# Gate rows of the second block by a DMA through DRAM instead of by products with ones

## The chip, the cores and the metric

The kernel runs on one core of a Trainium2 chip. The metric is the device time of one execution in microseconds (us), taken as the median of several runs. Its matrix work runs on TensorE (PE); VectorE (DVE) and ScalarE (ACT) prepare operands and take results out of PSUM; SyncE (SP) issues the weight loads.

## The reference

Two transformer-like blocks run one after the other, each of two layers, on 256 tokens of width 1024, in float32. The change lies in the second block, whose layers are (cut to what matters):

```python
sh1, sc1, gt1, sh2, sc2, gt2 = jnp.split(mod, N_MOD, axis=-1)      # mod = silu(c) @ w_mod + b_mod, one row of 1024 each
h = modulate(x, g_norm1[l], sh1, sc1)
z = h @ w_in[l]
...
x = x + gt1 * merge_branches(z, y_conv, y_four, y_attn, w_conv_out[l], w_four_out[l], w_attn_out[l], w_o[l])
x = x + gt2 * sq_relu_mlp(modulate(x, g_norm2[l], sh2, sc2), w_ff1[l], w_ff2[l])
```

`gt1` and `gt2` are the two gate rows: 1024 numbers, the same for all tokens, by which the output of the merge and of the MLP is multiplied before it is added to the residual. A second stream of 256 context tokens passes through the first of these layers in the same way, with its own gates. So there are three passes with two gate rows each: context in layer 0, tokens in layer 0, tokens in layer 1.

## The kernel before

**Precision and chunks.** Each float32 weight matrix is loaded in chunks of 1 MB into one of six buffers (`RAW`). ACT rounds a chunk into its high part (`HI`, line 713), DVE subtracts to get the low part (`LO`, line 1274), in place of the raw data. A product is then three matmuls: high by high, high by low, low by high. SP issues the load of chunk c when PE has used chunk c-6 (`load`, line 639); ACT and DVE split a chunk about three chunks before PE needs it (`ahead`). The order on every engine is the order of the program; each engine runs its own list and waits on semaphores.

**A pass of block 2.** The tokens are split in two tiles of 128 (t = 0, 1). After the input projection, the branches and attention, the end of a pass runs:

- *merge* (`merge_tile`, lines 2519 to 2539, on PE; `merge_step`, lines 1807 and 1810, on DVE): six products per tile, multiplied with the branch gates and summed into `M2` (`M` in the profile). PE does steps 0 to 3 of tile 0, steps 0 to 3 of tile 1, then steps 4 and 5 of tile 0, step 4 of tile 1, and only then turns `M2` of tile 0 (`tile_transposes`, line 2569), for which it waits until DVE has summed it; step 5 of tile 1 comes behind. Steps 4 and 5 read the attention output, split by ACT (`AHL`, line 713) and DVE (line 1971).
- *output* (`output_tile`, lines 2555 to 2557; `output_step`, lines 1824 and 1826 on DVE): the product with `w_o`, times the gate row `GTB`, added to the residual.
- *norm and turn* (`tile_squares` on ACT, `tile_norm` line 1872 on DVE, `last_transposes` line 2579 on PE): the residual of tile 1 is complete only after the last output product, so PE waits there for a chain DVE, ACT, DVE, GpSimd, DVE that makes `YN`. Fillers stand in this place: the modulation product of a later stage (`mod_chunk`, line 2205; not in the third pass) and `idle_products` (line 2008), whose results are thrown away.
- *MLP* (`mlp`), at whose end DVE multiplies by the second gate row, in the same `GTB` (lines 1361 and 1381).

**The gate rows.** The gates come out of the modulation as columns: `MOD` holds gate k*128+p in partition p, column k. What DVE needs is the row of 1024 in each of the 128 partitions. `gate_diagonals` (ACT, line 1050) makes eight diagonal matrices, 128x128 each (`DGA` or `DGB`); `gate_rows` on PE (line 2515) multiplies a matrix of ones by them, two products of 512 columns in plain float32; `gate_rows` on ACT (line 1057) copies the two PSUM banks into `GTB`, the first row with the factor 0.5. The first row product stands between step 3 of tile 1 and step 4 of tile 0 of the merge, the second between the fillers and `last_transposes`. `s_dgb`, `s_gt` and `s_gtc` tie the three together; PE waits once more on `s_gtc` in the MLP before the banks are used again.

Of the kernel before, what the change touches and what calls it, by code (L numbers as in the profile page):

```python
# [8 lines left out]
F32 = mybir.dt.float32  # L9
# [6 lines left out]
P = 128  # L16
D = 1024
# [214 lines left out]
def build(nc, a, out):  # L232

    with ExitStack() as ctx:
# [62 lines left out]
        NM2 = sb("NM2", [P, QH, 2])  # L297
        SM2 = sb("SM2", [P, QH, 2])
        RN2 = sb("RN2", [P, QH, 2])
        PMB = sb("PMB", [P, 2, 512])  # L300
# [30 lines left out]
        TM = sb("TM", [P, 2, 512], F32, at_pt)  # L331
        DGB = sb("DGB", [P, 8, P], F32, at_z)
        at_end = at[0]
# [8 lines left out]
        SD = sb("SD", [P, 2, S], F32, at_qt2)  # L342
        DGA = sb("DGA", [P, 8, P], F32, at_pm)
        CXP = sb("CXP", [P, 2, S + 2])
# [139 lines left out]
        s_tv = sem("tile_scaled_by_vector")  # L484
        s_dgb = sem("gate_diagonals")
        s_gt = sem("gate_rows")
        s_gtc = sem("gate_rows_copied")

# [128 lines left out]
        def _(sp):  # L617
# [39 lines left out]
            for l in range(DEPTH):  # L657
                for k, (src, kt, n) in enumerate(chunks1(l)):
# [7 lines left out]
                    if c == LAYERS[-1].c_mlp:  # L666

                        sp.wait_ge(s_src, SRC1 * l + 3)
                        sp.wait_ge(s_mcol, LAYERS[l].m_o.set + 1)
                        sp.dma_start(CTX[:, :, :], a["ctx_2"][0].rearrange("(t p) d -> p t d", p=P)).then_inc(s_ctx, 16)  # L670
            for q in PASSES:
                for k, (src, kt, n) in enumerate(chunks2(q)):
                    c = q.c - q.mini + k
                    load(c, src, kt, n)
            sp.wait_ge(s_out, 48)
# [35 lines left out]
        def _(act):  # L711
# [333 lines left out]

            def gate_diagonals(q, n, dg):

                act.wait_ge(s_modc, 12 * q.layer + 6 * n + 6)
                for k in range(8):
                    last = nc.scalar.activation(dg[:, k, :], IDM, ACT.Identity,  # L1050
                                                scale=MOD[:, q.layer, M_GT[n] + k, q.stream:q.stream + 1])
                last.then_inc(s_dgb, 1)

            def gate_rows(n, banks, factor):
                act.wait_ge(s_gt, n + 1)
                for j in range(2):
                    last = nc.scalar.activation(GTB[:, 512 * j:512 * j + 512], PS[:, banks[j], :], ACT.Identity,
                                                scale=factor)
                last.then_inc(s_gtc, 1)

# [43 lines left out]
            for q in PASSES:  # L1104
# [51 lines left out]
                for k in range(19):  # L1156
# [48 lines left out]
                    if k >= 8 and k % 2 == 0:  # L1205

                        j = k // 2 - 4
                        act.wait_ge(s_used, q.ck(k) + 1 + HL_N)
                        for t in range(NT):
                            last = nc.scalar.activation(GA[:, t, 512 * j:512 * j + 512],  # L1210
                                                        PS[:, t + (2 if k == 10 else 0), :], ACT.Tanh, scale=0.5)
                        last.then_inc(s_gfree, 1)
                    if k >= 11:
                        pair(pair_of(k))
# [5 lines left out]
                cast(AH[:, 4:8, :], YT[:, :, :]).then_inc(s_ath, 1)  # L1220
                gate_diagonals(q, 0, DGA)
                ahead(q.ck(20))
                ahead(q.ck(21))
                gate_rows(2 * q.p, (2, 5), 0.5)
                merged_high(q, 0)
# [3 lines left out]
                act.wait_ge(s_scl, 2 * q.layer + 2)  # L1229
                gate_diagonals(q, 1, DGB)  # L1230
                tile_squares(q, 0, R)
# [4 lines left out]
                last_high(q, *norm_scale(q, 1, q.stream))  # L1236
                gate_rows(2 * q.p + 1, (2, 3), 1.0)
                split(q.c_mlp + 2 + q.m_mlp.n)
# [16 lines left out]
        def _(dve):  # L1255
# [618 lines left out]
            for q in PASSES:  # L1874
# [108 lines left out]
                merged_low(q, 1)  # L1983
                dve.wait_ge(s_gtc, 2 * q.p + 1)
                output_step(q, 0, 0, R)
# [10 lines left out]
                mlp(q.mlp, q.c_mlp, q.u + 3, q.m_mlp)  # L1996
                dve.wait_ge(s_gtc, 2 * q.p + 2)
                add_group(q.c_mlp + 30 + q.m_mlp.n, 0, R, GTB, g0 + 9)
# [3 lines left out]
        def _(pe):  # L2002
# [226 lines left out]
            def mlp(q, c, u, m, ts, free=None, tiles=None):  # L2229
# [4 lines left out]
                for i in range(4):  # L2234
                    for j in range(2 if free and i == 0 else 0, 4):
# [10 lines left out]
                        if i == 0 and j == 2:  # L2246
                            mod_done(m)
                    if i == 0 and q >= DEPTH:

                        pe.wait_ge(s_gtc, 2 * (q - DEPTH) + 2)  # L2250
                    for j in range(4):
# [257 lines left out]

            def gate_rows(n, banks):  # L2510

                pe.wait_ge(s_dgb, n + 1)
                dg = DGB if n % 2 else DGA
                for j in range(2):
                    last = mm(PS[:, banks[j], :], ONES, dg[:, 4 * j:4 * j + 4, :].rearrange("p k n -> p (k n)"),
                              start=True, stop=True)
                last.then_inc(s_gt, 1)

            def merge_tile(q, t, n):
# [63 lines left out]
            for q in PASSES:  # L2583
# [126 lines left out]
                pe.wait_ge(s_oe2, 4 * q.p + 4 + 1)  # L2710
                gate_rows(2 * q.p, (2, 5))
                pe.wait_ge(s_atl, q.p + 1)
# [23 lines left out]
                pe.wait_ge(s_mf, 16 * q.p + 15)  # L2736
                gate_rows(2 * q.p + 1, (2, 3))
                if q.mini:
# [31 lines left out]
```

## Time and profile before

| what | value |
|---|---|
| time of the runs | 1768.95 us median of 3 (1768.64 to 1770.02) |
| the profiled execution: its own time, its span | 1768.58 us, 1766.8 us |
| busy: PE, DVE, ACT | 1745.3, 1150.9, 942.9 us |
| granted clock of TensorE, mean | 1.000 |
| share of 16 DMA engines used by the queue of the loads | 57.5% |

The span goes from the first to the last instruction that the profiler saw; 1.8 us of the execution lie around it. PE is busy 99% of the span, but its matmuls overlap in the records: a matmul of 512 columns is shown with 0.39 us and starts 0.23 us after the one before it. What an instruction costs PE is read from starts, not from durations. A plain float32 product of 512 columns stands as two records, so the four records of line 2515 at one place are the two products of one gate row.

### The profile page before, as it was taken

What the parts mean: (1) busy time and instruction counts of PE and PEld (TensorE: products, weight loads), DVE (VectorE), ACT (ScalarE), POOL (GpSimd) and SP (SyncE); (2) the same over time, 40 slices, a digit from 0 to 9 for tenths busy, and PEclk for the clock granted to TensorE, in tenths of its full rate; (3) what the DMA queues carried; (4) which work ended last, traced back from release to release, by engine and by line L of the source; (5) the groups of instructions that cost most, each with busy time, mean ns of one, the idle gap of its engine ahead of it and who ended that gap; (6) DMA issues with size and microseconds to landing.
All of it is one profiled execution on the core that took longest, in us unless ns stands there. A gap on an engine that the chain in (4) does not pass through costs nothing.

```text
span 1766.8 us, 23841 instructions
## 1 busy us (share of the span) xinstructions
PE 1745.3 (99%) x9834; PEld 1443.9 (82%) x9834; DVE 1150.9 (65%) x1376; ACT 942.9 (53%) x1269; POOL 46.8 (3%) x36
## 2 busy tenths in 40 slices
PE   8999999999999999999999999999999999999999
PEld 7868888886888888678888887778888886778887
DVE  6986555698656554586556754687566665776555
ACT  6555444565545444655445545656455546654443
POOL 0200000020000000000000000000000000000000
PEclk9999999999999999999999999999999999999999
DMA  8475555747555575745555556456555756345552
GB/s 299 148 260 172 191 191 193 250 151 267 188 191 191 188 262 168 274 148 190 197 191 191 187 170 227 154 165 217 191 190 191 239 167 224 122 155 182 192 192 78
DMA packets 226035, 342.06 MB, mean 194 GB/s; under 512 B 7716, under 2 KB 116616, under 8 KB 225928
## 3 DMA queue, kind: packets, MB, share of 16 engines
q1 hardware_dynamic: 225096, 339.27, 57.5%
q8 instruction: 78, 1.28, 0.3%
q10 hardware_dynamic: 832, 1.28, 0.2%
q14 instruction: 29, 0.24, 0.0%
HBM read 339.48 MB, written 1.05 MB: 193 GB/s over the span
## 4 chain that ended last, share of the span: by engine, by line
PE 85%; DVE 8%; ACT 3%; issue 2%; SPq 1%; DMA 1%; POOL 0%; POOLq 0%; ACTq 0%; DVEq 0%
PE PS L2169 14%; PE PS L2113 14%; PE PS L2114 14%; PE PS L2115 14%; PE PS L2173 8%; DVE LO L1274 3%; PE PS L2158 2%; PE PS L2160 2%; PE PS L2159 2%; ACT HI L713 1%; PE PS L2205 1%; PE PS L2557 1%; PE PS L2555 1%; PE PS L2556 1%; PE PS L2595 1%
## 5 line engine op out<-in xcount | busy, mean ns | idle before, releaser
L1274 DVE TENSOR_TENSOR LO<-RAW,HI 128x2048 fp32r<-128x2048 f32 x271 | 617.7, 2290 | 295.8 <-ACT HI L713 295.0
L713 ACT CAST HI<-RAW 128x2048 fp32r<-128x2048 f32 (+1 forms) x273 | 518.3, 1905 | 160.7 <-PE PS L2115 119.7
L2169 PE MATMUL PS<-AHL,HI 128*128 128x512 f32 x1120 | 267.0, 390 | 0.0
L2113 PE MATMUL PS<-HI,HIDH 128*128 128x512 f32 x640 | 250.1, 391 | 0.0
L2114 PE MATMUL PS<-LO,HIDH 128*128 128x512 f32 x640 | 249.3, 389 | 0.0
L2115 PE MATMUL PS<-HI,HIDL 128*128 128x512 f32 x640 | 249.1, 389 | 0.0
L2169 PEld LDWEIGHTS PS<-AHL,HI 128*128 128x128 f32 x1120 | 206.8, 188 | 40.7
L2113 PE MATMUL PS<-HI,AHL 128*128 128x512 f32 (+2 forms) x640 | 232.0, 362 | 1.4 <-DVE AHL L1308 1.4
L2115 PE MATMUL PS<-HI,AHL 128*128 128x512 f32 (+2 forms) x640 | 227.3, 355 | 0.0
L2114 PE MATMUL PS<-LO,AHL 128*128 128x512 f32 (+2 forms) x640 | 227.2, 355 | 0.0
L713 ACT COPY U<-PS 128x512 f32<-128x512 f32 x70 | 41.1, 587 | 253.5 <-PE PS L2173 253.5
L2173 PEld LDWEIGHTS PS<-AHL,LO 128*128 128x128 f32 x1120 | 143.6, 191 | 5.5
L2173 PE MATMUL PS<-AHL,LO 128*128 128x256 f32 x1120 | 145.3, 283 | 0.0
L2115 PEld LDWEIGHTS PS<-HI,HIDL 128*128 128x128 f32 x640 | 120.1, 188 | 25.3
L2113 PEld LDWEIGHTS PS<-HI,HIDH 128*128 128x128 f32 x640 | 120.3, 188 | 24.2
L2114 PEld LDWEIGHTS PS<-LO,HIDH 128*128 128x128 f32 x640 | 120.3, 188 | 23.9
L2113 PEld LDWEIGHTS PS<-HI,AHL 128*128 128x128 f32 x640 | 121.0, 189 | 22.1 <-issue 5.8
L2115 PEld LDWEIGHTS PS<-HI,AHL 128*128 128x128 f32 x640 | 120.8, 189 | 17.3
L2114 PEld LDWEIGHTS PS<-LO,AHL 128*128 128x128 f32 x640 | 121.0, 189 | 16.4 <-issue 0.5
L1433 DVE TENSOR_TENSOR U<-U,PS 128x512 f32<-128x512 f32 x70 | 48.1, 688 | 130.2 <-ACT U L713 123.8
L2158 PE MATMUL PS<-AHL,HI 128*128 128x256 f32 x304 | 87.1, 287 | 2.0 <-DVE AHL L1331 1.3
L2160 PE MATMUL PS<-AHL,LO 128*128 128x256 f32 x304 | 86.0, 283 | 0.0
(348 smaller groups left out, 2241.8 us busy)
## 6 DMA issues: line engine op xcount, KB each, us to landing
RAW<-in_w_ff SPq DMA_DIRECT2D x96, 1024.0 KB, 5.3
RAW<-in_w_in SPq DMA_DIRECT2D x78, 1024.0 KB, 5.2
RAW<-in_w_mod SPq DMA_DIRECT2D x48, 1024.0 KB, 5.1
RAW<-in_w_up SPq DMA_DIRECT2D x32, 1024.0 KB, 5.3
RAW<-in_w_down SPq DMA_DIRECT2D x32, 1024.0 KB, 5.0
RAW<-in_w_o SPq DMA_DIRECT2D x12, 1024.0 KB, 5.0
RAW<-in_w_out SPq DMA_DIRECT2D x8, 1024.0 KB, 6.4
RAW<-in_w_attn_out SPq DMA_DIRECT2D x6, 1024.0 KB, 5.1
```

Of the source, the lines that this page charges most:

```text
L713: return nc.scalar.copy(dst, src)
L1274: tt(LO[:, c % RAW_N, 0:n], RAW[:, c % RAW_N, 0:n], HI[:, NTH[c] % HL_N, 0:n].bitcast(F32), ALU.subtract).then_inc(s_lo, 1)
L1433: tt(up, up, PS[:, b:b + 2, 256:512], ALU.add).then_inc(s_ufree, 1)
L2113: mm(o, th, hi[:, j, :], start=first and j == 0, stop=False)
L2114: mm(o, th, lo[:, j, :], start=False, stop=False)
L2115: ins = mm(o, tl, hi[:, j, :], start=False, stop=last and j == kt - 1)
L2158: mm(o, wh, ah[:, j, :], start=j == 0, stop=False)
L2159: mm(o, wh, al[:, j, :], start=False, stop=False)
L2160: ins = mm(o, wl, ah[:, j, :], start=False, stop=j == KT - 1)
L2169: mm(PS[:, b + q, :], hi[:, j, 128 * q:128 * q + 128], AHL[:, j, :, :].rearrange("p a n -> p (a n)"), start=j == 0, stop=False)
L2173: ins = mm(PS[:, b + q, 0:256], lo[:, j, 128 * q:128 * q + 128], AH[:, j, :], start=False, stop=j == KT - 1)
L2205: last = mm(PS[32 * k:32 * k + 32, bank, :], C32[:, 4 * (j % 2) + k, at:at + 32], RAW[:, c % RAW_N, 512 * k:512 * k + 512], start=j == 0, ...
```

## The change

The gates stay columns a step longer and become rows on the way through DRAM. ACT scales the eight columns into a small tile `GSC` (128x8, one place for each of the six rows; `gate_columns`). SP writes it to a row of a DRAM tensor, `gate_rows`, element by element (`gate_to_dram`: the row's order is transposed to the tile's, so each 4 byte element stands alone), and later reads that row into all 128 partitions of `GTB` (`gate_spread`, 512 KB). DVE waits for this DMA (`s_gtb`) where it waited for ACT's copy. The diagonals, the two row products and the copies out of PSUM are gone, and so are `DGA`, `DGB` and PE's wait on `s_gtc`. Nothing is put where the products stood.

```diff
+            def gate_to_dram(n):
+                sp.wait_ge(s_gsc, n + 1)
+                sp.dma_start(gates[n].rearrange("(k p) -> p k", p=P), GSC[:, n, :],
+                             allow_slow_non_contiguous=True).then_inc(s_gd, 16)
+            def gate_spread(n):
+                sp.wait_ge(s_gd, 16 * n + 16)
+                sp.dma_start(GTB[:, :], gates[n].partition_broadcast(P)).then_inc(s_gtb, 16)
...
                     c = q.c - q.mini + k
+                    if c == q.ck(18):
+                        gate_to_dram(2 * q.p)
+                    if c == q.c_o + 1:
+                        sp.wait_ge(s_s2, q.att + 16)
+                        gate_spread(2 * q.p)
+                    if c == q.c_o + 3:
+                        gate_to_dram(2 * q.p + 1)
+                    if c == q.c_mlp + q.m_mlp.n + 6:
+                        sp.wait_ge(s_mf, 16 * q.p + 16)
+                        gate_spread(2 * q.p + 1)
                     load(c, src, kt, n)
...
-            def gate_diagonals(q, n, dg):
+            def gate_columns(q, n, factor):
                 act.wait_ge(s_modc, 12 * q.layer + 6 * n + 6)
-                for k in range(8):
-                    last = nc.scalar.activation(dg[:, k, :], IDM, ACT.Identity,
-                                                scale=MOD[:, q.layer, M_GT[n] + k, q.stream:q.stream + 1])
-                last.then_inc(s_dgb, 1)
-            def gate_rows(n, banks, factor):
-                act.wait_ge(s_gt, n + 1)
-                for j in range(2):
-                    last = nc.scalar.activation(GTB[:, 512 * j:512 * j + 512], PS[:, banks[j], :], ACT.Identity,
-                                                scale=factor)
-                last.then_inc(s_gtc, 1)
+                nc.scalar.activation(GSC[:, 2 * q.p + n, :], MOD[:, q.layer, M_GT[n]:M_GT[n] + 8, q.stream],
+                                     ACT.Identity, scale=factor).then_inc(s_gsc, 1)
...
+                    if k == 9:
+                        gate_columns(q, 0, 0.5)
...
-                gate_diagonals(q, 0, DGA)
+                gate_columns(q, 1, 1.0)
...
-                gate_rows(2 * q.p, (2, 5), 0.5)
...
-                gate_diagonals(q, 1, DGB)
...
-                gate_rows(2 * q.p + 1, (2, 3), 1.0)
...
-                dve.wait_ge(s_gtc, 2 * q.p + 1)
+                dve.wait_ge(s_gtb, 32 * q.p + 16)
...
-                dve.wait_ge(s_gtc, 2 * q.p + 2)
+                dve.wait_ge(s_gtb, 32 * q.p + 32)
...
-                    if i == 0 and q >= DEPTH:
-                        pe.wait_ge(s_gtc, 2 * (q - DEPTH) + 2)
...
-            def gate_rows(n, banks):
-                pe.wait_ge(s_dgb, n + 1)
-                dg = DGB if n % 2 else DGA
-                for j in range(2):
-                    last = mm(PS[:, banks[j], :], ONES, dg[:, 4 * j:4 * j + 4, :].rearrange("p k n -> p (k n)"),
-                              start=True, stop=True)
-                last.then_inc(s_gt, 1)
...
                 pe.wait_ge(s_oe2, 4 * q.p + 4 + 1)
-                gate_rows(2 * q.p, (2, 5))
                 pe.wait_ge(s_atl, q.p + 1)
...
                 pe.wait_ge(s_mf, 16 * q.p + 15)
-                gate_rows(2 * q.p + 1, (2, 3))
                 if q.mini:
                     idle_products(1, 512, 512)
                 pe.wait_ge(s_nt, 2 * q.p + 2)
```

On PE, in the first pass, between step 3 of tile 1 and step 4 of tile 0 of the merge, the kernel before has (names in brackets are semaphores; `attention_low` is DVE's split of the attention output, `AHL` the split activations):

```order
L2539 MATMUL PS<-HI,AHL 128x512
L2515 MATMUL PS<-DGA,CT 128x512 [waits gate_diagonals,head2_output_copied]
L2515 MATMUL PS<-DGA,CT 128x512
L2537 MATMUL PS<-HI,AHL 128x512 [waits merge_bank_free,chunk_split_done,attention_low]
L2538 MATMUL PS<-LO,AHL 128x512
```

and now

```order
L2535 MATMUL PS<-HI,AHL 128x512
L2536 MATMUL PS<-LO,AHL 128x512
L2537 MATMUL PS<-HI,AHL 128x512
L2535 MATMUL PS<-HI,AHL 128x512 [waits chunk_split_done,merge_bank_free,attention_low,head2_output_copied]
L2536 MATMUL PS<-LO,AHL 128x512
```

The two row products are gone, and the first matmul of the next step takes over the wait on the attention output.

On PE, at the second place of the first pass, ahead of `last_transposes` (line 2579, `tile_normed` is `YN`), before:

```order
L2205 MATMUL PS<-RAW,C_68 32x512 [waits raw_loaded_3]
L2205 MATMUL PS<-RAW,C_68 32x512 x3
L2515 MATMUL PS<-DGB,CT 128x512 [waits gate_diagonals,merge_bank_free]
L2515 MATMUL PS<-DGB,CT 128x512
L2579 MATMUL PS<-CT,YN 128x128 [waits tile_low,tile_normed]
L2579 MATMUL PS<-CT,YN 128x128
```

and now

```order
L2215 MATMUL PS<-RAW,C_68 32x512 [waits raw_loaded_3]
L2215 MATMUL PS<-RAW,C_68 32x512 x3
L2577 MATMUL PS<-CT,YN 128x128 [waits tile_low,tile_normed,merge_bank_free]
L2577 MATMUL PS<-CT,YN 128x128
L2577 MATMUL PS<-CT,YN 128x128 [waits tile_low]
```

The transposes follow the modulation product directly, behind the same wait for `YN`.

On SP, from the last chunk of the branch gates to the MLP of the first pass, the list is now (before, it is the same without the four rows of lines 674 and 679):

```order
L639 DMA RAW<-in_w_in 128x4x512 [waits chunk_used]
L674 DMA gate_rows<-GSC 128x8x1 [waits gate_columns_scaled]
L639 DMA RAW<-in_w_in 128x4x512 [waits chunk_used]
L639 DMA RAW<-in_w_conv_out 128x2x1024 [waits chunk_used]
L639 DMA RAW<-in_w_four_out 128x2x1024 [waits chunk_used]
L639 DMA RAW<-in_w_attn_out 128x4x512 [waits chunk_used] x2
L639 DMA RAW<-in_w_o 128x4x512 [waits chunk_used]
L679 DMA GTB<-gate_rows 128x1024 [waits gate_rows_in_dram,scores2]
L639 DMA RAW<-in_w_o 128x4x512 [waits chunk_used] x2
L674 DMA gate_rows<-GSC 128x8x1 [waits gate_columns_scaled]
L639 DMA RAW<-in_w_o 128x4x512 [waits chunk_used]
L639 DMA RAW<-in_w_ff_2 128x8x256 [waits chunk_used]
```

A store of 1024 single elements and a spread stand ahead of a load each, in four places of a pass: the second spread lies further on, ahead of the MLP's seventh weight chunk.

## Rows read from the trace of the kernel before

**Rows 1.** The page: PE's busy time, and the chain that ended last.
```profile
PE 1745.3 (99%) x9834; PEld 1443.9 (82%) x9834; DVE 1150.9 (65%) x1376; ACT 942.9 (53%) x1269; POOL 46.8 (3%) x36
...
PE 85%; DVE 8%; ACT 3%; issue 2%; SPq 1%; DMA 1%; POOL 0%; POOLq 0%; ACTq 0%; DVEq 0%
```

**Rows 2.** Timeline, PE, first pass: start, length, engine, line, count [idle before <-releaser].
```profile
777.17 1.88 PE L2515 MATMUL PS<-DGA,CT 128*128 128x512 f32 x4
778.49 0.79 PE L2537 MATMUL PS<-HI,AHL 128*128 128x512 f32 x1
...
787.45 1.09 PE L2569 MATMUL PS<-CT,M 128*128 128x128 f32 x8 [0.19 <-DVE M L1810]
```

**Rows 3.** Timeline, DVE, first pass, the same stretch.
```profile
767.94 2.29 DVE L1274 TENSOR_TENSOR LO<-RAW,HI 128x2048 fp32r<-128x2048 f32 x1 [2.33 <-ACT HI L713]
...
775.51 1.22 DVE L1971 TENSOR_TENSOR AHL<-YT,AHL 128x1024 fp32r<-128x1024 f32 x1
...
786.70 0.69 DVE L1810 TENSOR_TENSOR M<-M,TMB 128x512 f32<-128x512 f32 x1
```

**Rows 4.** Timeline, all engines, second pass: the sum of tile 0 and its transposes.
```profile
1162.86 0.69 DVE L1810 TENSOR_TENSOR M<-M,TMB 128x512 f32<-128x512 f32 x1
...
1163.64 1.06 PE L2569 MATMUL PS<-CT,M 128*128 128x128 f32 x8
```

**Rows 5.** Timeline, all engines, third pass: the same place, from tile 0's step 4.
```profile
1547.29 0.69 DVE L1807 SCALAR_TENSOR_TENSOR TMB<-GA,PS 128x512 f32<-128x512 f32 x1 [0.21 <-PE PS L2539]
...
1551.66 0.69 DVE L1810 TENSOR_TENSOR M<-M,TMB 128x512 f32<-128x512 f32 x1
...
1552.54 1.04 PE L2569 MATMUL PS<-CT,M 128*128 128x128 f32 x8
```

**Rows 6.** Timeline, all engines, first pass: the second row product.
```profile
814.80 1.92 PE L2205 MATMUL PS<-RAW,C 128*32 128x512 f32 x16
...
816.66 1.98 PE L2515 MATMUL PS<-DGB,CT 128*128 128x512 f32 x4
...
817.95 0.75 DVE L1872 TENSOR_SCALAR YN<-CTX,RS 128x1024 f32<-128x1024 f32 x1 [0.68 <-POOL RS L686]
...
818.76 1.09 PE L2579 MATMUL PS<-CT,YN 128*128 128x128 f32 x8
```

**Rows 7.** Timeline, PE, third pass: the second row product.
```profile
1579.72 1.88 PE L2515 MATMUL PS<-DGB,CT 128*128 128x512 f32 x4
1581.44 1.88 PE L2008 MATMUL PS<-CT 128*128 128x512 f32 x4
1583.77 1.09 PE L2579 MATMUL PS<-CT,YN 128*128 128x128 f32 x8 [0.46 <-DVE YN L1872]
```

**Rows 8.** Timeline, PE, the start of the kernel.
```profile
5.05 2.93 PE L2008 MATMUL PS<-CT 128*128 128x384 f32 x4 [5.05 <-DMA CT<-constants]
...
10.95 2.12 PE L2008 MATMUL PS<-CT 128*128 128x384 f32 x6
14.16 0.36 PE L2113 MATMUL PS<-HI,AHL 128*128 128x264 f32 x1 [1.09 <-DVE AHL L1308]
```

**Rows 9.** Timeline, all engines, third pass: a load and its split.
```profile
1542.80 0.37 SPq L639 DMA_DIRECT2D RAW<-in_w_o  x1
...
1556.43 1.91 ACT L713 CAST HI<-RAW 128x2048 fp32r<-128x2048 f32 x1 [0.37 <-PE PS L2539]
```

**Rows 10.** Line 639 in a window around that load.
```profile
DMA to landing us min/median/max: 6.1/6.1/6.1
```

**Rows 11.** DMA issues of the whole span: KB each, median us to landing.
```profile
out<-X ACTq DMA_DIRECT2D x1, 512.0 KB, 2.8
...
IFB<-in_igate_b SPq DMA_DIRECT2D x1, 4.0 KB, 6.6
```

**Rows 12.** Waits: engine, line, releaser: us in total, times, longest.
```profile
ACT HI L713 <- DMA RAW<-in_w_ff: 7.4, 2, 3.9
```

More of the change, by code:

```diff
@@ L298, in build @@
         SM2 = sb("SM2", [P, QH, 2])
+        GSC = sb("GSC", [P, 2 * len(PASSES), 8])
         RN2 = sb("RN2", [P, QH, 2])
@@ L331, in build @@
         TM = sb("TM", [P, 2, 512], F32, at_pt)
-        DGB = sb("DGB", [P, 8, P], F32, at_z)
         at_end = at[0]
@@ L342, in build @@
         SD = sb("SD", [P, 2, S], F32, at_qt2)
-        DGA = sb("DGA", [P, 8, P], F32, at_pm)
         CXP = sb("CXP", [P, 2, S + 2])
@@ L484, in build @@
         s_tv = sem("tile_scaled_by_vector")
-        s_dgb = sem("gate_diagonals")
-        s_gt = sem("gate_rows")
-        s_gtc = sem("gate_rows_copied")
+        s_gsc = sem("gate_columns_scaled")
+        s_gd = sem("gate_rows_in_dram")
+        s_gtb = sem("gate_rows_spread")
+        gates = nc.dram_tensor("gate_rows", (2 * len(PASSES), D), F32, kind="Internal").ap()
         def tiled(w, l, r, kt, c, n):
```

## The prediction

> **What bounds the kernel now.** I read the page first, then PE's chain of waits, then the timelines of the six places where a gate row is multiplied. The page shows PE busy 99% of the span, and the chain that ended last runs 85% on PE [rows 1]. So time that is taken from PE counts, but only up to the next wait on PE; what matters is which wait follows each removed product. At both places of a pass a wait does follow: on DVE's sum of the merged tile behind the first, on the normed tile behind the second. Timelines of DVE and of all engines at these places show what ends the waits [rows 3 to 7].
>
> **The first row product.** Its four records start 1.72 us before the filler that follows them in the third pass (1579.72 to 1581.44 [rows 7]), and in the first pass the same four records stand at the merge [rows 2]. So PE's list loses 3 x 1.72 = 5.2 us here. Where does that time go? PE runs on with step 4 of tile 0. That step needs the split attention output, which DVE finishes at 775.51 + 1.22 = 776.73, before the product started at 777.17 [rows 2, 3]: no new wait there. Then come step 5 of tile 0, step 4 of tile 1 and the transposes of tile 0, which wait for DVE's sum `M`.
>
> - First pass: DVE ends `M` at 786.70 + 0.69 = 787.39, and PE, which had been idle 0.19 us, starts the transposes at 787.45 [rows 2, 3]. DVE's last wait before that is the one of 2.33 us ahead of 767.94, for ACT, before any of the removed work [rows 3]; from there to `M` no row of its timeline has an idle time. So DVE doesn't come earlier when PE does. PE arrives 1.72 us sooner and waits 1.72 us longer. Gain 0.
> - Second pass: `M` ends at 1162.86 + 0.69 = 1163.55, PE turns it at 1163.64 [rows 4]. With the 0.06 us from signal to start of the first pass, PE could start at 1163.61. Gain 0.03.
> - Third pass: here DVE did wait 0.21 us for PE's step 4 [rows 5]. Counting the small overlap of neighbouring DVE instructions it can be about 0.3 us earlier, so `M` ends at 1552.35 - 0.3 = 1552.05 and PE turns it at 1552.11 instead of 1552.54 [rows 5]. Gain 0.4.
>
> Sum of the first products: 0.45 us, with 5.2 us as the far end if DVE did not bind and 0 as the near end. I take 0.45, since DVE's row ends within 0.06 to 0.2 us of PE's start in all three passes.
>
> **The second row product.** In the first pass it stands from 816.66 to about 818.6, and the transposes behind it start at 818.76, right after DVE's `YN` ends at 817.95 + 0.75 = 818.70 [rows 6]. `YN` comes from the output product of tile 1, through DVE, ACT, DVE and GpSimd; none of these read the gate row of the second product. So the product lay in the shadow of that chain, and its removal gives idle time: 818.76 - 816.72 = 2.0 us. In the third pass PE was idle 0.46 us even with product and filler [rows 7]; now the filler runs alone and PE is idle about 0.46 + 1.72 = 2.2 us. Gain 0 in each.
>
> **ACT.** Eight diagonals and two copies go at each place, one activation of 128x8 comes. What ACT does next in these stretches waits for PE or DVE, or feeds DVE, which is itself full; I count 0. The second copy stood ahead of two casts of MLP chunks that PE uses later. If that helps, it helps by less than the copy, and not on PE's path.
>
> **The DMAs.** SP's list gets four issues a pass. None of their own waits is late: the scaled columns are made long before, the last scores come about when the load behind the spread would be released anyway, and `GTB` has been read out before the MLP loads start. What is queued behind them is the next weight load. The tightest is the load of the last `w_o` chunk in the third pass: issued at 1542.80, landed 6.1 us later, and cast by ACT at 1556.43, when PE (not the DMA) let it go [rows 9, 10]. That leaves 13.6 - 6.1 = 7.5 us for the 4 KB store of single elements ahead of it. The trace shows no such store. From below, a contiguous store of 512 KB takes 2.8 us to land; from above, another 4 KB transfer in pieces of 16 byte took 6.6 us amid the start's crowd [rows 11]. Both fit in 7.5 us; if the time went with the number of pieces (four times as many), it would be 26 us and would not. I take some 3 us, the side of the store, because most of the 6.6 us is waiting behind other transfers. Cost 0; the spreads (512 KB) are of the first kind. They come among MLP loads for which ACT does wait in places (7.4 us in two waits [rows 12]), yet PE's splits are a few chunks ahead there.
>
> On such stores the Trainium skill speaks against the change: "DMA: Bandwidth & Descriptors", section "Rules for kernel authors", says that a strided last dimension becomes one descriptor per element. That makes 1024 descriptors for 4 KB. No run here shows yet what they cost; by the rule the upper bound above is nearer, and the price is that of the rival on DMA below.
>
> **Sum.** 1768.58 - 0.45 = 1768.1 us for the profiled execution. That one lies 0.37 us below the median of the runs, so against the median the forecast is 1768.95 - 0.45 = 1768.5 us: no change that can be told. What a measurement can tell here is about 0.2%, that is 3.5 us.
>
> **Rival 1: the clock falls in the new gaps (slower).** After the change PE has six idle times of 1.3 to 2.2 us that it did not have: 1.9, 1.7 and 1.3 us ahead of the transposes of `M`, 2.0, 2.0 and 2.2 us ahead of those of `YN`, each followed by 0.9 us of transposes. The trace shows what the low level costs: after the idle start, four products of 384 columns take 2.93 us, 0.73 each, where six take 2.12 us, 0.35 each, once PE has worked for some microseconds [rows 8]. That is 1.2 against 2.4 GHz. A spell of 2.93 us at the low level loses 2.93 x (1 - 0.35/0.73) = 1.5 us. Against it: PE has been idle 1.09 us at 14.16 and the next matmuls run at the full level [rows 8]. But nothing in the trace is idle for 2 us after the start. The Trainium skill ("TensorE: Matmul & The Clock Gate", section "HAM oscillation — how this bites in real kernels") tells of matmul bursts with waits between them that come back at half clock; the trace agrees for the start alone. The rival is decided by the number of gaps that end in a spell: three, say those ahead of `YN`, give 1768.5 + 4.5 = 1773 us, which is slower than can be missed; all six give 1777.5; one or two stay within no change. From three on it is slower.
>
> **Rival 2: PE gets its 5.2 us (faster).** Were DVE able to move up with PE, all three first products would count: 1768.95 - 5.2 = 1763.8 us. For it speaks PE's 99%; against it DVE's unbroken row and the wait that PE already had [rows 2, 3].
>
> **Rival 3: the element store is slow (slower).** If the store took 13 us instead of 3, the last `w_o` chunk would be cast 5 us late in each pass, and after the slack of the split behind it perhaps 3 us of that would reach PE: + 9 us, 1777 us. It decides from 7.5 us on.
>
> **How the numbers follow.** No change by the sum above, with up to two cold spells in it: 0.62. Rival 1 with three or more: 0.23. Rival 2 or another gain: 0.10. Rival 3 or another loss: 0.05. So faster 0.10, same 0.62, slower 0.28. The likeliest case alone lies within 1767.5 to 1769.5. The range takes the spells up to four (1768.5 + 6 = 1774.5) and goes down to 1765.5, where part of the 5.2 us would show; a tenth is left out on each side.
>
> **What would show it.** In the profile after: PE's first transposes (`M`) start right after DVE's sum, with an idle time of 1.3 to 1.9 us ended by DVE in all three passes; those of `YN` show about 2 us ended by DVE's `YN`. The matmuls behind them have the same 0.39 us for 512 columns (no cold spell); double durations there would be rival 1. The store lands within some 3 us and ACT's cast of the `w_o` chunk is still released by PE. I am wrong if the waits on `M` are shorter than 1 us (rival 2), if durations double behind the gaps (rival 1), or if ACT's cast is released by the load (rival 3).

## The result, and the profile after

| | before | after |
|---|---|---|
| time of the runs | 1768.91 us median of 12 (1768.34 to 1770.02) | 1774.12 us median of 12 (1770.6 to 1775.03) |
| profiled execution: its own time, its span | 1768.58, 1766.8 us | 1774.2, 1772.4 us |
| mean granted clock, profiled execution | 1.000 | 0.998 |

The ratio is 1.0025, 95% interval [1.0017, 1.0032]: the kernel became slower by 0.25%, where no change was forecast. The time lies inside the range (1765.5 to 1774.5), near its upper end.

The page after, its lines on busy time, on the queue of the loads and on the chain that ended last; they answer to [rows 1]:

```profile
PE 1739.0 (98%) x9810; PEld 1442.6 (81%) x9810; DVE 1150.6 (65%) x1376; ACT 923.7 (52%) x1215; POOL 46.7 (3%) x36
...
q1 hardware_dynamic: 232200, 342.44, 60.4%
...
PE 80%; DVE 10%; ACT 4%; issue 2%; DMA 2%; SPq 1%; POOL 0%; POOLq 0%; DVEq 0%; ACTq 0%
```

PE is busy 6.3 us less, yet the span is 5.6 us longer. The chain has moved from PE to DVE, ACT and DMA. What PE waits for after (releaser: us in total, times, longest):

```profile
PE PS L2567 <- DVE M L1820: 4.7, 3, 1.9
PE PS L2577 <- issue: 4.2, 2, 2.1
PE PS L2577 <- DVE YN L1882: 2.2, 1, 2.2
PE PS L2225 <- ACT ROWS L733: 1.7, 1, 1.7
```

The first three lines are the six idle times behind the removed products. The releaser `issue` is `YN` as well: in the first pass DVE's instruction

```profile
820.75 0.75 DVE L1882 TENSOR_SCALAR YN<-CTX,RS 128x1024 f32<-128x1024 f32 x1 [0.67 <-POOL RS L706]
```

ends at 820.75 + 0.75 = 821.50, and the transposes start at 821.61. The fourth line is new, at a place of which no step of the prediction spoke: some 25 us ahead of the first row product.

**The six waits.** Timeline of PE after, the transposes of `M` (L2567) and of `YN` (L2577) in the three passes, with the filler behind (start, length, count, [idle before]). They answer to the last rows of [rows 2 and 4 to 7]:

```profile
790.28 1.09 PE L2567 MATMUL PS<-CT,M 128*128 128x128 f32 x8 [1.94 <-DVE M L1820]
...
821.61 1.06 PE L2577 MATMUL PS<-CT,YN 128*128 128x128 f32 x8 [2.08 <-issue]
...
1167.05 1.09 PE L2567 MATMUL PS<-CT,M 128*128 128x128 f32 x8 [1.58 <-DVE M L1820]
...
1198.40 1.37 PE L2577 MATMUL PS<-CT,YN 128*128 128x128 f32 x8 [2.08 <-issue]
1199.56 2.34 PE L2018 MATMUL PS<-CT 128*128 128x512 f32 x4
...
1556.79 1.09 PE L2567 MATMUL PS<-CT,M 128*128 128x128 f32 x8 [1.15 <-DVE M L1820]
...
1588.10 1.96 PE L2577 MATMUL PS<-CT,YN 128*128 128x128 f32 x8 [2.17 <-DVE YN L1882]
1589.86 2.09 PE L2018 MATMUL PS<-CT 128*128 128x512 f32 x4
```

The idle times are those forecast. But behind the gaps at 1198 and 1588 the next products run slowly: four records of the filler take 2.34 and 2.09 us (1.25 in the first pass), and eight transposes 1.96 instead of 1.06. The granted clock of 10 us windows around the three gaps ahead of `YN`, as a table by windows shows it (start:end, length, busy us of each engine, PEclk, DMA share, GB/s):

```profile
815.00:825.00 10.00, 7.78 (x49) 4.93 (x48) 6.50 (x15) 6.62 (x14) 0.56 (x1) 1.00 0.77 247
...
1195.00:1205.00 10.00, 7.92 (x53) 5.73 (x42) 7.36 (x14) 8.58 (x13) 0.56 (x1) 0.83 0.47 154
1585.00:1595.00 10.00, 7.83 (x42) 5.97 (x41) 7.14 (x13) 8.62 (x13) 0.56 (x1) 0.83 0.52 197
```

Behind the same gap the clock stays full in one pass and falls to the low level for some 3 us in two.

**The stores.** All DMA issues after, the two new lines (KB each, median us to landing):

```profile
GTB<-gate_rows SPq DMA_DIRECT2D x6, 512.0 KB, 5.2
...
gate_rows<-GSC SPq DMA_DIRECT2D x6, 4.0 KB, 13.8
```

A store of 4 KB in single elements takes 13.8 us, where 512 KB take 5.2. What it does to its neighbours shows in the first pass. SP, ACT and PE after (SPq rows are issues):

```profile
730.09 0.51 SPq L674 DMA_DIRECT2D gate_rows<-GSC  x1
731.92 0.37 SPq L639 DMA_DIRECT2D RAW<-in_w_in  x1
...
745.39 1.90 ACT L733 CAST HI<-RAW 128x2048 fp32r<-128x2048 f32 x1 [2.01 <-DMA RAW<-in_w_in]
...
755.56 0.59 ACT L733 COPY ROWS<-PS 128x512 f32<-128x512 f32 x1
...
756.21 0.66 PE L2225 MATMUL PS<-CT,ROWS 128*128 128x128 f32 x4 [1.70 <-ACT ROWS L733]
```

and the same place before:

```profile
728.52 2.61 SPq L639 DMA_DIRECT2D RAW<-in_w_in  x2
...
740.35 3.71 ACT L713 CAST HI<-RAW 128x2048 fp32r<-128x2048 f32 x2
...
752.72 0.59 ACT L713 COPY ROWS<-PS 128x512 f32<-128x512 f32 x1
...
753.37 0.66 PE L2215 MATMUL PS<-CT,ROWS 128*128 128x128 f32 x4
```

Times to landing of the loads of line 639 in this stretch, before and then after (min/median/max):

```profile
DMA to landing us min/median/max: 4.8/5.1/5.8
```

```profile
DMA to landing us min/median/max: 5.9/11.5/13.5
```

The load behind the store (731.92) lands after 13.5 us, at 745.4. ACT stands still for it 2.01 us, its list is in order, so the copy of `ROWS` that comes later in the list is late, and PE waits 1.70 us for that copy.

The last `w_o` chunk of the third pass, the place that the prediction took for the tightest, shows the same thing in part. Its load lands after 14.4 us, and ACT after stands still for it, where PE had released the cast before [rows 9]:

```profile
1561.91 1.92 ACT L733 CAST HI<-RAW 128x2048 fp32r<-128x2048 f32 x1 [1.55 <-DMA RAW<-in_w_o]
```

PE does not wait for this cast.

**The ledger.** With the row products taken out, the two lists of PE are the same, so the shift of each start against before can be followed through the span:

| place after (us) | shift gained | what |
|---|---|---|
| to 641 | +1.1 | scatter ahead of any changed part (a load landed 0.8 us later) |
| 756 | +1.7 | `ROWS` late, behind the store |
| 780 to 790 | -1.7 +1.7 | first product gone, wait on `M` |
| 842 | +0.6 | DVE late: a load issued ahead of the spread lands 0.6 us later (+0.4 in the kernel with the stores alone below, which has no spread) |
| 1157 to 1167 | -1.7 +1.7 | the same in the second pass |
| 1199 | +1.2 | low clock behind the gap ahead of `YN` |
| 1547 to 1557 | -1.6 +1.3 | third pass: 0.3 us gained |
| 1584 to 1588 | -1.6 +1.7 | second product gone, wait on `YN` |
| 1588 to 1592 | +1.3 | low clock behind that gap |
| sum | +5.6 | the rows, rounded, add up to 5.7 |

### The profile page after: what moved, and what is told of

Same layout as the page of the kernel before. It is cut to its first block, busy times and chain, and to the rows that moved or that the text cites. A ratio compares the mean times of both kernels' runs of the same rounds, so it can differ in the third digit from the quotient of the medians.

```text
span 1772.4 us, 23754 instructions
## 1 busy us (share of the span) xinstructions
PE 1739.0 (98%) x9810; PEld 1442.6 (81%) x9810; DVE 1150.6 (65%) x1376; ACT 923.7 (52%) x1215; POOL 46.7 (3%) x36
## 4 chain that ended last, share of the span: by engine, by line
PE 80%; DVE 10%; ACT 4%; issue 2%; DMA 2%; SPq 1%; POOL 0%; POOLq 0%; DVEq 0%; ACTq 0%
PE PS L2179 14%; PE PS L2123 13%; PE PS L2124 13%; PE PS L2125 13%; PE PS L2183 7%; DVE LO L1284 4%; ACT HI L733 2%; PE PS L2168 1%; PE PS L2170 1%; PE PS L2169 1%; PE PS L2215 1%; DMA RAW<-in_w_in 1%; PE PS L2555 1%; PE PS L2553 1%; PE PS L2554 1%
```

## The experiments

Two costs were in sight, the store (with the loads behind it) and the clock behind the gaps. Ratios are against the kernel before in the same batch (1770.3, 1770.0, 1770.6 and 1769.3 us in the four timed batches), with 95% intervals. Each of the first four kernels changes one of the two costs, or both.

**Filler alone.** The products of 512 columns that the third pass already had are put where the second row product stood:

```diff
                 pe.wait_ge(s_mf, 16 * q.p + 15)
+                idle_products(1, 512, 512)
                 if q.mini:
```

> The changed kernel with two products of 512 columns of constants (results thrown away) in each pass where the second row product stood. Theory A (the loss is cold spells of TensorE behind the 2 us waits for YN, some 3 us of the 5.2, and the late weight load behind the element store in the first pass, some 2 us): the spells go, granted clock 1.000 in every run, about 1771 us. Rival B (the DMAs alone make the loss, the low clock costs nothing that reaches the end): 1774 us as before the edit, with or without the spells. Rival C (the clock alone): 1769 us.

Measured: 1772.22 us, 1.0011 [1.0002, 1.0020]. The gaps of 2 us ahead of `YN` are gone; the wait on `ROWS` is there in all three passes. PE's waits in its profile:

```profile
PE PS L2225 <- ACT ROWS L733: 2.6, 3, 1.4
PE PS L2577 <- DVE YN L1882: 0.5, 1, 0.5
```

Here one low spell stands behind the gap ahead of `M` in the first pass (1.92 us), in its profile:

```profile
790.56 1.09 PE L2567 MATMUL PS<-CT,M 128*128 128x128 f32 x8 [1.92 <-DVE M L1820]
...
793.32 0.63 PE L2537 MATMUL PS<-HI,AHL 128*128 128x512 f32 x1
```

0.63 us for 512 columns instead of 0.39: about 1.6 us lost. So the first gap ahead of `M` can do it too, and the full clock that was expected in every run did not come: five of the eleven have a mean clock of 0.999.

**Contiguous store alone.** Each partition writes its eight gates as one piece of 32 bytes; the row then holds them in the columns' order, so these kernels leave out the right order of the gates:

```diff
-                sp.dma_start(gates[n].rearrange("(k p) -> p k", p=P), GSC[:, n, :],
-                             allow_slow_non_contiguous=True).then_inc(s_gd, 16)
+                sp.dma_start(gates[n].rearrange("(p k) -> p k", p=P), GSC[:, n, :]).then_inc(s_gd, 16)
```

> The changed kernel with the store of the gate columns written in the tile's own order, 32 bytes in a piece instead of 4 (the row that is read back then has its 1024 gates in another order: this leaves the right order of the gates out). It tells what the small pieces cost. Theory A: the store lands in 4 us or less instead of 13.8, PE's wait of 1.7 us for the copied modulation rows in the first pass goes, the clock stays at 0.996 to 0.998: about 1772 us. Rival B: 1769 us. Rival C: 1774 us.

Measured: 1772.88 us, 1.0014 [1.0005, 1.0023]. No wait on `ROWS` is left, the loads at the first store land in 5.0 to 6.6 us, and the low spells are those of the kernel after. Its timeline at the third pass:

```profile
1586.79 1.84 PE L2576 MATMUL PS<-CT,YN 128*128 128x128 f32 x8 [2.17 <-DVE YN L1881]
1588.42 2.22 PE L2017 MATMUL PS<-CT 128*128 128x512 f32 x4
```

**The stores alone, on the kernel before.** `gate_columns` and the six stores are added to the kernel before; nothing reads the rows.

> The kernel before with the scaled columns and the six element stores added at the places of the changed kernel; diagonals, row products and copies stay, nothing reads the stored rows. Theory A: the store's price alone, about 1.7 us in the first pass and little in the others: 1770.5 to 1771 us at a granted clock of 1.000. Rival B: 1773 to 1774 us. Rival C: 1769 us.

Measured: 1772.19 us, 1.0014 [1.0005, 1.0023]. PE's row at the place of the fourth wait:

```profile
755.57 0.66 PE L2239 MATMUL PS<-CT,ROWS 128*128 128x128 f32 x4 [1.41 <-ACT ROWS L728]
```

No row product was removed here, and still the wait is there: the stores alone make it. The time is above the 1770.5 to 1771 us that were expected. The profiled run (1771.30 us, clock 1.000) is one of six at 1771.1 to 1772.2 us; the other five stand at 1773.2 to 1774.1 us, all with a mean clock of 0.998 or 0.999. So a part of this loss may be low clock as well; in which place, no profile shows.

**Both together:** filler and contiguous store.

> Both edits: fillers at the second place and the store in pieces of 32 bytes (right order of the gates left out). Theory A: both losses gone, the 0.4 us that the first products gave remain, 1768.5 to 1769 us, clock 1.000. If a third loss exists (the spreads, the longer waits for M), it shows here as what is left above 1769 us; I expect less than 0.6 us of it.

Measured: 1769.91 us, 0.9999 [0.9991, 1.0008]. Its store and its third pass:

```profile
gate_rows<-GSC SPq DMA_DIRECT2D x6, 4.0 KB, 4.9
```

```profile
1585.00 1.09 PE L2576 MATMUL PS<-CT,YN 128*128 128x128 f32 x8 [0.46 <-DVE YN L1881]
1585.93 1.25 PE L2017 MATMUL PS<-CT 128*128 128x512 f32 x4
```

The four ratios make a table of two by two: the filler is worth 0.0014 with the element store (1.0025 to 1.0011) and 0.0015 with the contiguous one (1.0014 to 0.9999), about 2.6 us; the store 0.0011 without filler and 0.0012 with it, about 2.0 us. Neighbouring intervals touch, but the two differences agree, and the costs add. Neither theory of a single cause holds. With both costs gone the kernel is as fast as before, which is the sum that the prediction had without them; the six spreads, which are in this kernel too, cost nothing that can be told.

**Another queue for the store.** The row's order needs single elements. Does their price come from SP's queue, on which the loads stand behind them? ACT issues the store right behind `gate_columns`, on its own queue (the two rows of a pass get a semaphore each); the filler stays:

```diff
+                act.wait_ge(s_gsc, 2 * q.p + n + 1)
+                act.dma_start(gates[2 * q.p + n].rearrange("(k p) -> p k", p=P), GSC[:, 2 * q.p + n, :],
+                              allow_slow_non_contiguous=True).then_inc(s_gd[n], 16)
...
-                    if c == q.ck(18):
-                        gate_to_dram(2 * q.p)
...
-                    if c == q.c_o + 3:
-                        gate_to_dram(2 * q.p + 1)
```

> The changed kernel with a filler of 4 products of 512 columns where the second row product stood, and with the two element stores of a pass issued by ACT on its own queue, right behind the activation that makes the columns. Theory A (the store costs because the weight loads stand behind its 1024 pieces in the same queue): on another queue the loads pass, the first load of the first pass lands within some 6 to 8 us instead of 13.4, PE's wait for ACT's copy of ROWS (1.4 us with the filler alone) is gone, and the time is that of before, 1770.3 us, ratio 1.000 within 0.0008, where the filler alone had 1.0011. Rival (the pieces occupy the DMA engines themselves, whatever the queue): the loads near them land late as before, ratio 1.001 like the filler alone.

Measured: 1769.74 us, 1.0001 [0.9992, 1.0010]. And the same stores on the kernel before, without filler and spread:

> The kernel before with the activation of the gate columns and the six element stores added, now issued on ACT's own queue; nothing reads the rows. On SP's queue the same addition had ratio 1.0014. If the price lies in the weight loads that stand behind the pieces on one queue: 1.000 within 0.0005, and no wait of PE on ROWS over 0.5 us. If pieces cost by the engines that they occupy, whatever the queue: 1.001 or more.

Measured: 1769.78 us, 0.9996 [0.9987, 1.0005], against 1.0014 with the stores on SP's queue. Both times came out as the theory of the queue expected, and yet it is wrong. The first store stands 39 us earlier here, since ACT issues it as soon as it can. Issues of the first pass in the first of the two kernels, and the landing of the three loads of line 639 from 689.7 to 702 us:

```profile
690.93 0.40 ACTq L1062 DMA_DIRECT2D gate_rows<-GSC  x1
695.15 0.37 SPq L639 DMA_DIRECT2D RAW<-in_w_in  x1
700.60 0.37 SPq L639 DMA_DIRECT2D RAW<-in_w_mod  x1
```

```profile
DMA to landing us min/median/max: 5.3/9.7/12.5
```

The shortest of the three is the load issued ahead of the store, at 689.7 us. On SP's queue with nothing beside them, the loads of this place land after 5.0 us. So the loads on the other queue don't pass the pieces; they are as late as behind them. Two kernels take queue and place apart. SP's queue, at the earlier place:

```diff
-                    if c == q.ck(18):
+                    if c == q.ck(13):
```

> The changed kernel with the filler (1.0011), and the first element store of a pass issued on SP's own queue five chunks earlier (ahead of the load at about 694 us in the first pass, not of the one at 732). With the stores on ACT's queue the time was that of before, but its trace shows the loads beside a store landing after 12 to 14 us all the same; what differed too was the place of the first store, 39 us earlier. Theory place (a late load costs only where its split has no slack): the loads behind the store land late at 694 us as well, no wait on ROWS follows, ratio 1.000 within 0.0005. Theory queue (SP's queue is the price): ratio 1.001 as before the move.

Measured: 1769.87 us, 1.0001 [0.9992, 1.0010]. The store takes 13.7 us, the two loads behind it 9.1 and 12.0, and PE's product with `ROWS` starts without a wait:

```profile
gate_rows<-GSC SPq DMA_DIRECT2D x6, 4.0 KB, 13.7
```

```profile
DMA to landing us min/median/max: 9.1/10.6/12.0
```

```profile
754.80 0.66 PE L2225 MATMUL PS<-CT,ROWS 128*128 128x128 f32 x4
```

And ACT's queue, at the place that the changed kernel had (`gate_columns` at k == 14 instead of 9):

> The kernel with filler and with the stores on ACT's queue (1.0001), the first store of a pass now issued by ACT at the place where SP had issued it (about 730 us in the first pass, behind the gate activation of chunk 14). Theory place: the load beside it lands after 12 us or more, PE waits 1 to 1.5 us for ROWS in the first pass, ratio 1.0007 to 1.0012. Theory queue: no such wait, ratio 1.000 within 0.0005.

Measured: 1771.91 us, 1.0012 [1.0003, 1.0021]. The wait is back, and ACT stands still for the same load. The landing of the loads of line 639 from 728 to 745 us, ACT and PE:

```profile
DMA to landing us min/median/max: 8.6/12.2/14.3
```

```profile
745.92 1.90 ACT L723 CAST HI<-RAW 128x2048 fp32r<-128x2048 f32 x1 [2.84 <-DMA RAW<-in_w_in]
```

```profile
756.73 1.12 PE L2218 MATMUL PS<-CT,ROWS 128*128 128x128 f32 x4 [2.15 <-ACT ROWS L723]
```

The four records of PE take 1.12 us, where they take 0.66 at the full level: a low spell stands right behind this wait, and all eleven runs have a mean clock of 0.999. So a late load can bring low clock with it.

The place sets the price, not the queue. With SP's store in the early place, the load behind it is issued at 694.4 us and lands at 706.4; ACT's next cast of a chunk comes at 709.48 and waits for no load. At 732 us the split behind had 5.6 us of slack.

**The sum first.** If DVE's sum `M` eats the first row product, an earlier sum should bring it out. DVE splits a chunk for the output product between steps 4 and 5 of tile 0, long before it is needed; the split goes behind step 5:

```diff
                 ahead(q.ck(20))
                 merge_step(q, 0, 4)
-                ahead(q.ck(21))
                 merge_step(q, 0, 5)
+                ahead(q.ck(21))
                 merge_step(q, 1, 4)
```

On the kernel with the filler and the stores on ACT's queue (and so at the earlier place):

> As the kernel with the stores on ACT's queue, and DVE does the sum of step 5 of tile 0 (M) ahead of the split of the chunk that it did before it, 2.29 us earlier. If the sum on DVE is what ate the first row products (waits on M of 1.9, 1.6 and 1.2 us), these waits go to under 0.3 us each and the time falls by 4.0 to 4.7 us against the same kernel without the new order: ratio 0.9975 to 0.998 against before if the store on ACT's queue costs nothing, 0.9985 to 0.9990 if it costs 2 us. Rival (the next wait takes it: the split moved behind the sum is late for the output product, or AHL of the merged tile): less than 1.5 us gained.

Measured: 1765.58 us, 0.9976 [0.9966, 0.9986]: faster than before and after, and it computes all that the reference asks for. DVE and then PE in the first pass:

```profile
784.84 0.69 DVE L1810 SCALAR_TENSOR_TENSOR TMB<-GA,PS 128x512 f32<-128x512 f32 x1
785.57 0.69 DVE L1813 TENSOR_TENSOR M<-M,TMB 128x512 f32<-128x512 f32 x1
786.18 2.29 DVE L1277 TENSOR_TENSOR LO<-RAW,HI 128x2048 fp32r<-128x2048 f32 x1
```

```profile
786.40 1.04 PE L2560 MATMUL PS<-CT,M 128*128 128x128 f32 x8
```

The sum ends at 786.26, PE comes at 786.40 without a wait, and so in all three passes. The split is late for nobody but by 0.46 us at the output product of the first pass. With the contiguous store instead (the order of the gates left out):

> The changed kernel with the filler, with the store in 32 byte pieces (which leaves the order of the gates out: the row is the columns' order) and with DVE's sum M ahead of the split. Without the new order this had ratio 0.9999. If DVE's sum is the bound behind the first row product, it falls by 4.0 to 4.7 us: 0.9973 to 0.9977, 1765.7 us. If another wait stands right behind, over 0.999.

Measured: 1765.68 us, 0.9976 [0.9966, 0.9985], from 0.9999 without the new order: 4.1 us by the ratios. And the control, the new order on the kernel before:

> The kernel before with the new order on DVE alone (sum M ahead of the split), row products in place. Theory: PE's list is then full up to the transposes, so only the idle time ahead of them goes, 0.2 to 0.4 us a pass: ratio 0.9994 to 0.9999. If the new order by itself were worth 2 us or more, the gain of the two kernels above would be the order's and not the row products': ratio 0.9989 or less.

Measured: 1769.48 us, 0.9999 [0.9990, 1.0008]. The order is worth nothing while PE's list is full; it and the removed products are worth 4.2 us together, out of the 5.2 that the products take.

**Without the filler, sum first.**

> The fastest kernel so far (stores on ACT's queue, sum M ahead of the split) without the fillers where the second row product stood. Its three idle times ahead of the transposes of YN, 2.1 to 2.2 us, come back; no idle time stands ahead of the transposes of M. If the cold spells come from the gaps ahead of YN, two or three of them of 1.2 to 1.4 us each return: ratio 0.9990, 1768.0 to 1768.5 us, and matmuls of 512 columns at double duration some 1 to 4 us behind these gaps in the profile. Rival (the spells needed the gaps ahead of M too, or the filler's gain was something else than clock): as with the fillers, 0.9976 within 0.0005.

Measured: 1768.30 us, 0.9983 [0.9974, 0.9992], between the two theories and unclear by the ratio. In its profile the three gaps are there (2.08, 2.08 and 2.17 us), and no product behind them is slow. The same kernel, profiled once more:

> The kernel without fillers and with the sum M first, profiled once more: its eleven times fell in two groups, four of 1765.7 to 1766.0 us and seven of 1768.1 to 1769.2 us, and the profiled one was of the first, with no cold spell. If the second group is the cold spells, a profile of it (7 chances in 11) shows the same three gaps of 2.1 to 2.2 us ahead of the transposes of YN, and matmuls at double duration behind two of them, 2.4 to 3 us lost together, mean clock 0.998. If the clock is 1.000 in a run of the second group, its 2.7 us are something else.

Measured: 1767.51 us, mean clock 0.998. The gaps are there again without a slow product behind them; the low spell of this profile is elsewhere, in the first block:

```profile
411.00 3.17 PE L2208 MATMUL PS<-RAW,C 128*32 128x512 f32 x16
```

against 1.92 us for the same sixteen records in the profile before. It comes behind waits of 0.5 to 0.7 us, where the other profile has waits of 0.7 to 0.8, and makes about the whole difference of the two (1767.51 against 1765.68 us). Nor does the mean clock part the eleven times before it: the run of 1766.00 us has 0.998, that of 1768.10 us 0.999. So this expectation was missed: that the slower runs of this kernel lose their time behind `YN` isn't shown, and whether the filler is still worth anything once the sum comes first stays open. What is shown is the count over all runs: a mean clock of 0.998 or less in 27 of 35 runs of the kernels that have the gaps ahead of `YN` (11 of 12 of the kernel after, 9 of 11 with the contiguous store, 7 of 12 of this one), and in 8 of 211 runs of all others, the kernel before among them; in none of the 55 that have the filler and the gaps ahead of `M`. A single spell does not reach that limit: the profiles with one spell behind `M` have 0.999, and so do 32 of these 55 runs; of the other 156 runs 25 have 0.999 or less.

## Why the prediction was wrong

- **What bounds it, and the first product: right.** Waits on `M` of 1.9, 1.7 and 1.3 us were forecast, and 1.94, 1.58 and 1.15 came; the gain by the ledger is 0.0, 0.0 and 0.3 us, where 0, 0.03 and 0.4 were forecast. That DVE's row binds is shown by the sum put first, which brings out 4.1 us, and by its control, which brings nothing. Rival 2 falls.
- **The second product: its step "Gain 0 in each" failed.** The idle times are right (2.08, 2.08 and 2.17 us for 2.0, 2.0 and 2.2), and DVE's `YN` did set the end. But the product was not free filling: it kept the clock up through the wait. Without it two of three gaps in the profile end in a spell that loses 1.2 and 1.3 us, near the 1.5 us estimated from the start of the kernel, and putting a filler there gives 2.6 us back. Rival 1 had mechanism and price (the four and six products that it counts in the row of the start are records, which leaves the price as it is), yet its number of spells that still count as no change, two, was taken by itself.
- **The DMAs: the step "Cost 0" failed,** in two of its choices. The store was taken at some 3 us, the price of a contiguous store of 512 KB; it lands after 13.8 us (bounds were 2.8 and 26). And the tight place was sought at the last `w_o` chunk, which had 7.5 us to spare; it was the chunk right behind the first store of a pass. That load, issued at 730.8 before, lands at 736.6 and is cast at 742.2, so it had 5.6 us, and it lost about 7.7. Five chunks earlier the same store costs nothing, and another queue in the same place doesn't help. Rival 3 had the length (13 us) and the wrong place and price. Its sign did show, in the third pass at the last `w_o` chunk, where ACT's cast was released by the load; but no wait of PE followed from it. 3 us a pass were put down; the ledger has 1.7 us in one pass, and the element store measured 2.0 us by the table and 2.5 us on the kernel before, where a part may be clock.
- **ACT: right for the work removed,** but ACT is the way by which the late load reaches PE: its cast waits, and what stands behind the cast in its list is not DVE's work but `ROWS`, for PE.
- **How the numbers follow: failed in the form.** The cases were taken as exclusive, each with its own point from which it is slower, and neither of the two costs that came reaches 3.5 us alone. 2.0 and 2.6 us came together, a case that was given no chance. With -0.45 from the sum they make 1773.1, and 1774.1 was measured; the rest is of the size of the scatter in the ledger. And 3.5 us as what a measurement can tell was too coarse: the interval is 0.08% to either side, 1.3 us, so each of the two costs could be told. That the time lies inside the range is luck: the upper part of the range stood for three and four spells, not for two spells and a store.

On the store the Trainium skill ("DMA: Bandwidth & Descriptors", section "Rules for kernel authors") had spoken against the change: one descriptor per element. The trace agrees: on the kernel before with the stores alone the queue of the loads has 231,336 packets instead of 225,096, that is 1040 more for each store of 1024 elements. The same page of the Trainium skill (section "Issuing engines are not separate DMA queues") says that transfers run on the same 16 engines and interleave, whichever engine started them. The runs agree: beside the store on ACT's queue the loads landed after up to 12.5 us in the early place and 14.3 us in the late one, where 5.0 is usual.

## What to carry to other kernels

Before a product is taken out of a wait, ask what else it did there: here the work in the shadow of a wait kept TensorE's clock up, and a filler of thrown-away products in the same place gave back 2.6 us. Once the sum came first, whether the filler still pays was not settled. Count a DMA by its pieces, not its bytes; look at the first loads issued near it, on whatever queue, and at everything that stands behind their consumer in its list, and put scattered transfers where those loads have slack. And where several costs each stay under what can be measured, add them before saying no change.

## What the runs showed of the hardware

- 4 KB in 1024 pieces of 4 bytes landed after 13.8 us (median of six) among 1 MB loads of the same queue, and after 9.4 to 16.1 us on the other queue (three kernels); in 128 pieces of 32 bytes after 4.9 us. Loads issued at 730 to 740 us, while such a store was under way, landed after up to 13.5 us instead of 4.8 to 5.8 with the store on their own queue, and after up to 14.3 us with it on the other.
- An idle time of 1.9 to 2.2 us in work at the full level could be followed by the low level (1.2 GHz), though not always: in the profile of the kernel after behind two of the three gaps ahead of `YN`, in the two profiles without filler and with the sum first behind none of six, and behind the first gap ahead of `M` in three of the five profiles that have the filler and this gap. In one profile it came behind a wait of 2.15 us for `ROWS`. Such a spell lasted about 3 us and lost 1.2 to 1.6 us. Behind 1.15 and 1.58 us ahead of `M`, and behind 1.41 to 1.70 us ahead of `ROWS`, none was seen.
- One spell came without any gap over 0.8 us (at 411 us, in the second profile without filler and with the sum first). What decides between one execution and the next stays open.
